# A layer norm's variance sums and a scan's output products, moved on TensorE into the visit of the next round's key norm

## The chip, the cores and the metric

The kernel runs on one core of one Trainium2 chip. The metric is the device time of one execution in microseconds (us). In the profile the engines are PE (TensorE's matmuls), PEld (its weight loads), DVE (VectorE), ACT (ScalarE), POOL (GpSimd) and SP (SyncE, which here issues most of the DMAs).

## The reference

One layer works on 256 tokens of width 2048 in float32. A root-mean-square norm, one wide input projection, three branches, a gated merge, an output projection and a last norm:

```python
h = rmsnorm(x, norm_w[l])
p = h @ w_in[l]                                  # 2048 x 17552 weights
oa = rwkv7_branch(pa, ...)                       # first scan, 16 heads of 64
ob = mamba2_branch(pb, ...)                      # second scan, 16 heads of 64
oc = short_conv_branch(pc, ...)
yb = jnp.einsum('btnw,nwd->btnd', o, w_branch[l])
merged = jnp.sum(sigmoid(gates) * yb, axis=2)
x = x + merged @ w_out[l]
return rmsnorm(x, final_norm_w)
```

The lines of the branches that the change touches are these. In the first scan the key is normed by head, and the decay and `a` come from small products of rank 64. Its output goes through a layer norm by head:

```python
log_w = -jax.nn.softplus(-(w0 + jnp.tanh(dw) @ w2)) - 0.5
a = jax.nn.sigmoid(a0 + da @ a2)
kh = kk / jnp.maximum(jnp.sqrt(jnp.sum(kk * kk, axis=-1, keepdims=True)), 1e-12)
...
var = jnp.mean(jnp.square(y - mean), axis=-1, keepdims=True)
yn = (y - mean) * lax.rsqrt(var + RW_LN_EPS)
```

In the second scan the output product is

```python
y_diag = jnp.einsum('bcgjls,bcsgjp->bclgjp', scores[:, :, :, None] * seg, xc)
```

## The kernel before

Every float32 weight is split into two parts, `whi` and `wlo` (`fp32r`), and TensorE multiplies the activations by both. ScalarE writes `whi` (L454), VectorE then writes `wlo` as the difference (L848), and TensorE needs both. The weights come in chunks of 512 input rows by 256 columns (1 MB of `raw` for two column tiles, by DMAs of SP) through a ring of four slots. ScalarE may overwrite a slot when TensorE has used the chunk four before (`chunk_used`), and TensorE starts a chunk when VectorE has split it (`lo_done`).

The middle of the kernel is eight rounds `j`, one for each pair of heads. A round is 40 *slots* `t` of half a chunk each: in a slot TensorE does four pairs of a 512-column matmul (L1353) and a 256-column matmul (L1356). Chunk c of a round is used in slots 2c and 2c+1. All four engines have the order of their work written out by hand, slot by slot, in `main(j, last)`: `for t in range(SLOTS)` with `if t == ...` blocks. The last round has 12 chunks of its own, and from its slot 24 on TensorE works on the gates' matmuls in the same list of slots.

At the end of some slots TensorE interrupts this stream for the small float32 products of the scans. The text calls this a *visit*. The waits for a visit's operands stand ahead of the slot's last matmul (`ready_behind`). Three visits matter:

- the visit behind slot 28 (`t == V_VAR`): four products with `head1` give the layer norm's variance sums (L1680, `var_mm`), and four give the second scan's output (L1687 and L1688, `yb_mm`).
- the visit behind slot 33 (all rounds but the last): `norm_and_logits(j + 1, 7)` gives the sums of the next round's key norm (L1379, `kk_mm`) and its two rank products (L1383 and L1384, `lora_mm`).
- the visit behind slot 4 of the next round: transposes and scores, which wait for `prod_ok` of VectorE (L1051 to L1065).

What follows from them on the other engines is: ScalarE's root of the variance (L718 and L720, `var_rt`), VectorE's reciprocal of it (L1206) and the three operations that end the first scan's output (L1212, L1215 and L1217); VectorE's second scan output (L1189, `ob_d`, and L1192); VectorE's floor of the key sums (L887 and L889, `kk_max`), ScalarE's root of them (L496, `kk_rt`), VectorE's reciprocal (L894) and GpSimd's product (L397, `kh`); ScalarE's two tanh and the shift to sigmoids (L501, L502 and L505, `sig_wa`), VectorE's running sum over them (L899) and GpSimd's second product (L402). ScalarE's low copies are L467, VectorE's folds L854. Root and tanh lie in different function tables of ScalarE, so the stream holds a table load ahead of L718 and one ahead of L501.

VectorE's splits stand at even slots: in slot t the split of the chunk that TensorE uses from slot t + 4 on. The split of slot 36 is thus for the next round's slot 0, and the split of slot 38 for its slot 2.

## Time and profile before

| what | before |
| --- | --- |
| median of 3 runs | 1118.74 us (1118.48 to 1118.74) |
| span of the profiled execution | 1119.5 us |
| PE busy | 1106.4 us (99%) |
| PEld busy | 923.2 us (82%) |
| DVE busy | 802.8 us (72%) |
| ACT busy | 611.5 us (55%) |
| POOL busy | 44.4 us (4%) |
| PE's granted clock | 9 or more tenths of full speed in every slice |

The profiled execution's own time is the span of 1119.5 us, 0.7 us above the median of the runs. Busy shares are means over the whole kernel. In the rounds (110 to 655 us) VectorE is busier than 72%: 102.8 to 105.4 us of each 120 us between 120 and 600 us.

### The profile page before, as it was taken

The page shows a single profiled execution, that of the slowest core. Times are in us where ns is not written, and L with a number is a line of the kernel's source. Part 1 is how long each engine was busy: PE and PEld are TensorE (multiplying, and loading weights), DVE is VectorE, ACT ScalarE, POOL GpSimd, SP SyncE. Part 2 cuts the span into 40 slices and gives each one's busy share as a digit, 9 for nine tenths or more (in the row PEclk, how much of TensorE's full clock was granted, in tenths as well). Part 3 has the DMA queues.
Part 4 walks back from the last instruction along what each step waited for, and adds up shares of the span by engine and source line. Part 5 has one row for each costly group of instructions (what it writes and reads, how often), then busy time and mean ns, then how long its engine had stood idle before and what let it go on. Part 6 is the DMA issues. An engine that isn't in the chain of part 4 may idle for free.

```text
span 1119.5 us, 23001 instructions
## 1 busy us (share of the span) xinstructions
PE 1106.4 (99%) x8054; PEld 923.2 (82%) x8054; DVE 802.8 (72%) x1243; ACT 611.5 (55%) x931; POOL 44.4 (4%) x72
## 2 busy tenths in 40 slices
PE   8999999999999999999999999999999999999997
PEld 6888888888888888888888788888888888888885
DVE  4788889888897988879888857545555555556564
ACT  5656576565756657566565645444344444435443
POOL 3000000000000000000000030000000000000000
PEclk9999999999999999999999999999999999999999
DMA  7666656566465564756556464766666576657663
GB/s 199 188 170 170 176 136 174 158 169 165 131 172 161 157 176 124 192 146 173 145 156 182 141 203 151 225 191 196 196 189 192 164 225 192 199 182 279 200 194 107
DMA packets 254412, 197.25 MB, mean 176 GB/s; under 512 B 23095, under 2 KB 206624, under 8 KB 253856
## 3 DMA queue, kind: packets, MB, share of 16 engines
q1 hardware_dynamic: 251604, 195.81, 60.2%
q10 hardware_dynamic: 2764, 0.85, 0.3%
q8 instruction: 27, 0.44, 0.2%
q14 instruction: 17, 0.14, 0.0%
HBM read 193.71 MB, written 2.11 MB: 175 GB/s over the span
## 4 chain that ended last, share of the span: by engine, by line
PE 98%; DMA 0%; ACT 0%; SPq 0%; DVE 0%; issue 0%
PE ps L1353 31%; PE ps L1356 15%; PE ps L1452 12%; PE ps L1454 12%; PE ps L1453 12%; PE ps L1739 3%; PE ps L1738 3%; PE ps L1740 3%; PE ps L1486 1%; PE ps L1663 1%; PE ps L1336 1%; PE ps L1522 0%; PE ps L1383 0%; DMA o<-in_x 0%; PE ps L1623 0%; PE ps L1687 0%
## 5 line engine op out<-in xcount | busy, mean ns | idle before, releaser
L848 DVE TENSOR_TENSOR wlo<-raw,whi 128x1024 fp32r<-128x1024 f32 (+1 forms) x356 | 437.4, 1241 | 215.0 <-ACT whi L454 212.9
L1353 PE MATMUL ps<-hx,whi 128*128 128x512 f32 (+1 forms) x1440 | 522.9, 405 | 0.0
L454 ACT ACTIVATE whi<-raw 128x1024 fp32r<-128x1024 f32 (+1 forms) x356 | 370.3, 1051 | 252.7 <-PE ps L1454 178.7
L1356 PE MATMUL ps<-hx,wlo 128*128 128x256 f32 (+1 forms) x1440 | 404.1, 281 | 0.0
L1353 PEld LDWEIGHTS ps<-hx,whi 128*128 128x128 f32 (+1 forms) x1440 | 269.1, 187 | 70.2 <-issue 5.4
L1356 PEld LDWEIGHTS ps<-hx,wlo 128*128 128x128 f32 (+1 forms) x1440 | 270.8, 188 | 0.4
L1452 PE MATMUL ps<-whi,hx 128*128 128x512 f32 x384 | 150.3, 391 | 0.0
L1454 PE MATMUL ps<-whi,hx 128*128 128x512 f32 x384 | 149.5, 389 | 0.0
L1453 PE MATMUL ps<-wlo,hx 128*128 128x512 f32 x384 | 149.4, 389 | 0.0
L1452 PEld LDWEIGHTS ps<-whi,hx 128*128 128x128 f32 x384 | 72.1, 188 | 15.0 <-issue 0.2
L1454 PEld LDWEIGHTS ps<-whi,hx 128*128 128x128 f32 x384 | 72.1, 188 | 15.0
L1453 PEld LDWEIGHTS ps<-wlo,hx 128*128 128x128 f32 x384 | 72.1, 188 | 14.8
L1454 PE MATMUL ps<-whi,olo 128*128 128x512 f32 x192 | 74.7, 389 | 0.0
L1452 PE MATMUL ps<-whi,ohi 128*128 128x512 f32 x192 | 74.7, 389 | 0.0
L1453 PE MATMUL ps<-wlo,ohi 128*128 128x512 f32 x192 | 74.7, 389 | 0.0
L1738 PE MATMUL ps<-whi,hx 128*128 128x512 f32 x128 | 50.0, 390 | 0.0
L1740 PE MATMUL ps<-whi,hx 128*128 128x512 f32 x128 | 49.8, 389 | 0.0
L1739 PE MATMUL ps<-wlo,hx 128*128 128x512 f32 x128 | 49.8, 389 | 0.0
L1453 PEld LDWEIGHTS ps<-wlo,ohi 128*128 128x128 f32 x192 | 36.0, 188 | 7.5
L1452 PEld LDWEIGHTS ps<-whi,ohi 128*128 128x128 f32 x192 | 36.0, 188 | 7.5
L1454 PEld LDWEIGHTS ps<-whi,olo 128*128 128x128 f32 x192 | 36.0, 188 | 7.4
L467 ACT ACTIVATE lots<-ps 128x256 f32<-128x256 f32 x48 | 17.5, 382 | 39.5 <-issue 20.1
(281 smaller groups left out, 1040.3 us busy)
## 6 DMA issues: line engine op xcount, KB each, us to landing
raw<-in_w_in SPq DMA_DIRECT2D x548, 256.0 KB, 3.2
raw<-in_w_branch SPq DMA_DIRECT2D x96, 256.0 KB, 3.8
raw<-in_w_out SPq DMA_DIRECT2D x64, 256.0 KB, 3.6
o<-in_x SPq DMA_DIRECT2D x3, 1024.0 KB, 6.1
acb<-acs_rows SPq DMA_DIRECT2D x7, 256.0 KB, 3.3
out_y<-lots SPq DMA_DIRECT2D x5, 256.0 KB, 2.6
o<-in_x SPq DMA_DIRECT2D x2, 512.0 KB, 5.3
lots<-in_final_norm_w SPq DMA_DIRECT2D x1, 1024.0 KB, 10.2
```

The lines of the kernel that those rows point to most:

```text
L454: sc.activation(whi[:, slot, :, 0:width], raw[:, slot, :, 0:width], ACT.Copy).then_inc(hi_done, 1)
L467: sc.activation(dst, ps[:, bank + t, T:2 * T], ACT.Copy).then_inc(low_out, 1)
L848: tt(wlo[:, slot, :, 0:width], raw[:, slot, :, 0:width], whi[:, slot, :, 0:width].bitcast(F32), ALU.subtract).then_inc(lo_done, 1)
L1336: return mm(ps[:, X_BANK[k % 6], b * P:(b + 1) * P], xtok[:, b, k * P:(k + 1) * P], rdiag[:, b, :], start=True, stop=True)
L1353: mm(ps[0:rows, bank, :], whi[:, slot, k, wcol], hx[:, kt].rearrange("p a t -> p (a t)"), start=first, stop=False, skip_group_check=True)
L1356: return mm(ps[0:rows, bank, 0:T], wlo[:, slot, k, wcol], hhi[:, kt, :], start=False, stop=last, skip_group_check=True)
L1452: mm(dst, xh[:, kt, r], whi_o[:, slot, k, :], start=kt == 0, stop=False)
L1453: mm(dst, xh[:, kt, r], wlo_o[:, slot, k, :], start=False, stop=False)
L1454: op = mm(dst, xl[:, kt, r], whi_o[:, slot, k, :], start=False, stop=kt == 2 * nq - 1)
L1738: mm(dst, hhi[:, kt, r], whi_o[:, y % RING, k, :], start=kt == 0, stop=False)
L1739: mm(dst, hhi[:, kt, r], wlo_o[:, y % RING, k, :], start=False, stop=False)
L1740: op = mm(dst, hlo[:, kt, r], whi_o[:, y % RING, k, :], start=False, stop=kt == KT - 1)
```

## The change

The constant `V_VAR` goes from 28 to 33, and the call of `norm_and_logits(j + 1, 7)` moves behind the products of `V_VAR`. So TensorE has one visit behind slot 33 in place of two behind slots 28 and 33. In it the variance sums come first, then the second scan's output products, then the next round's key sums and rank products.

```diff
@@
-V_VAR = V_ST + NC
+V_VAR = 33
@@ half_logits (ScalarE)
-                sc.activation(tanhs[:, 1, :], C[:, 0:T], ACT.Tanh, scale=0.5,
+                sc.activation(tanhs[:, 1, :], C[:, T:2 * T], ACT.Tanh, scale=0.5,
@@ main (ScalarE)
                     if t == V_VAR + 1:
                         act.wait_ge(s["var_mm"], j + 1)
+                        if not last:
+                            act.wait_ge(s["lora_mm"], j + 2)
                         sc.activation(nrm[:, 0:P], C[:, 0:P], ACT.Sqrt, scale=1.0 / 64, bias=eps3[:, 1:2])
                         for e in range(2):
-                            op = sc.activation(nrm[side(e), P:T], B[side(1 - e), P:T], ACT.Sqrt, scale=1.0 / 64,
+                            op = sc.activation(nrm[side(e), P:T], A[side(1 - e), T:T + P], ACT.Sqrt, scale=1.0 / 64,
                                                bias=eps3[side(e), 1:2])
@@
                     if t == 35 and not last:
                         kk_root(j + 1)
+                        act.wait_ge(s["ob_d"], j + 1)
                         half_logits(j + 1)
@@ kk_floor (VectorE)
-                    op = ts(ksq[side(e), P:T], ps[side(1 - e), bank, T:T + P], 1e-24, None, ALU.max)
+                    op = ts(ksq[side(e), P:T], ps[side(1 - e), bank, 0:P], 1e-24, None, ALU.max)
@@ main (VectorE)
-                    if t == 32:
+                    if t == V_VAR + 3:
                         dve.wait_ge(s["var_rt"], j + 1)
                         v.reciprocal(rin, nrm).then_inc(s["ln_v"], 1)
@@
-                    if t == 34:
+                    if t == V_VAR + 4:
                         dve.wait_ge(s["ln_v"], j * 3 + 1)
                         tt(yo, yc, rin, ALU.mult).then_inc(s["ln_v"], 1)
@@ main (TensorE)
                     if t == V_VAR:
                         pe.wait_ge(s["ysq_ok"], j + 1)
-                    if t == 33 and not last:
+                    if t == V_VAR and not last:
                         pe.wait_ge(s["kk_sq"], j + 2)
-                        pe.wait_ge(s["var_rt"], j + 1)
-                        pe.wait_ge(s["ob_d"], j + 1)
@@
-                    if t == 33 and not last:
-                        norm_and_logits(j + 1, 7)
@@
                         op.then_inc(s["yb_mm"], 1)
+                        if not last:
+                            norm_and_logits(j + 1, 7)
```

The places of the sums in PSUM move with it (the second halves go to other banks), so that the four groups of products can stand side by side. No instruction is added or removed on any engine but a few register instructions. Since the blocks of ScalarE and VectorE are tied to `V_VAR`, their instructions move too: ScalarE's roots of the variance to slot 34, VectorE's second scan output to slot 34, its reciprocal to slot 36 and the three operations behind it to slot 37.

On TensorE, in a round but the last, this stood around the visit behind slot 33 before (L1379 are the key sums, L1383 and L1384 the rank products):

```order
L1353 MATMUL ps<-hx,whi 128x512
L1501 REGISTER_ALU
L1356 MATMUL ps<-hx,wlo 128x256 [waits ob_d,var_rt,kk_sq]
L1379 MATMUL ps<-lots,head 64x128 x4
L1382 ISA
L1383 MATMUL ps<-lr,lorat 128x256 [waits lora_in]
L1384 MATMUL ps<-lr,lorat 128x256
L1362 REGISTER_ALU
```

and this stands there now (L1679 are the variance sums, L1686 and L1687 the second scan's output products, L1382 the key sums, L1386 and L1387 the rank products):

```order
L1356 MATMUL ps<-hx,whi 128x512
L1504 REGISTER_ALU [waits ysq_ok]
L1359 MATMUL ps<-hx,wlo 128x256 [waits kk_sq]
L1679 MATMUL ps<-lots,head 64x128 x4
L1686 MATMUL ps<-lots 64x256 [waits seg_g,xst_ok]
L1687 MATMUL ps<-lots 64x128
L1686 MATMUL ps<-lots 64x256
L1687 MATMUL ps<-lots 64x128
L1382 MATMUL ps<-lots,head 64x128 x4
L1385 ISA
L1386 MATMUL ps<-lr,lorat 128x256 [waits lora_in]
L1387 MATMUL ps<-lr,lorat 128x256
```

The eight matmuls of the visit behind slot 28 came in ahead of the others, and two waits of the visit are gone.

On ScalarE, at slots 34 and 35 (the first row is the split of slot 34, L496 the root of the key sums, L501 the first tanh):

```order
 L454 ACTIVATE whi<-raw 128x1024 [waits chunk_used]
-L495 REGISTER_ALU
+L719 REGISTER_ALU [waits var_mm]
+L720 ACT_TABLE_LOAD
+L720 ACTIVATE lots<-ps,eps 128x128 [waits lora_mm]
+L722 ACTIVATE lots<-ps,eps 64x128 x2
 L496 ACTIVATE lots<-lots 128x256 [waits kk_max]
-L501 REGISTER_ALU [waits lora_mm]
+L501 REGISTER_ALU [waits lora_mm,ob_d]
 L501 ACT_TABLE_LOAD
 L501 ACTIVATE lots<-ps,halfb 128x256
```

The table load and the three roots of the variance came in between the split and the root of the key sums; the tanh also wait for `ob_d` now.

On VectorE, at slots 34 to 38, this stood before (L1212 to L1217 end the first scan's output, L894 is the reciprocal of the key norm, L899 the running sum, L848 the splits of slots 34, 36 and 38):

```order
L848 TENSOR_TENSOR wlo<-raw,whi 128x1024 [waits hi_done]
L1212 TENSOR_TENSOR lots<-lots 128x256 [waits ln_v]
L1215 ISA [waits bon_b,ln_v]
L1215 SCALAR_TENSOR_TENSOR lots<-lots,prm 128x256
L1217 REGISTER_ALU [waits ln_v]
L1217 SCALAR_TENSOR_TENSOR o<-lots 128x256
L894 RECIPROCAL lots<-lots 128x256 [waits kk_rt]
L899 SCALAR_TENSOR_TENSOR lots<-restart,lots 128x256 [waits sig_wa]
L847 REGISTER_ALU
L848 TENSOR_TENSOR wlo<-raw,whi 128x1024 [waits hi_done]
L847 REGISTER_ALU
L848 TENSOR_TENSOR wlo<-raw,whi 128x1024 [waits hi_done]
```

and this stands there now (L897 and L902 are the reciprocal and the running sum, L851 the splits of slots 36 and 38, L1209 the reciprocal of the variance's root, L1215 to L1220 the end of the first scan's output):

```order
L897 RECIPROCAL lots<-lots 128x256 [waits kk_rt]
L902 SCALAR_TENSOR_TENSOR lots<-restart,lots 128x256 [waits sig_wa]
L850 REGISTER_ALU
L851 TENSOR_TENSOR wlo<-raw,whi 128x1024 [waits hi_done]
L1209 RECIPROCAL lots<-lots 128x256 [waits var_rt]
L1215 TENSOR_TENSOR lots<-lots 128x256 [waits ln_v]
L1218 ISA [waits bon_b,ln_v]
L1218 SCALAR_TENSOR_TENSOR lots<-lots,prm 128x256
L1220 REGISTER_ALU [waits ln_v]
L1220 SCALAR_TENSOR_TENSOR o<-lots 128x256
L850 REGISTER_ALU
L851 TENSOR_TENSOR wlo<-raw,whi 128x1024 [waits hi_done]
```

Between the splits of slots 36 and 38, which stood next to each other, there are now a reciprocal and three more operations.

## Rows read from the trace of the kernel before

**Rows 1.** The page, part 4: the chain that ended last, by engine.

```profile
PE 98%; DMA 0%; ACT 0%; SPq 0%; DVE 0%; issue 0%
```

**Rows 2.** Timeline (start us, length us, engine, line), PE, visit behind slot 28, round 1.

```profile
221.85 0.28 PE L1356 MATMUL ps<-hx,wlo 128*128 128x256 f32 x1
...
222.92 0.39 PE L1688 MATMUL ps<-lots 128*64 128x128 f32 x4
223.25 0.50 PE L1353 MATMUL ps<-hx,whi 128*128 128x512 f32 x1
223.58 0.28 PE L1356 MATMUL ps<-hx,wlo 128*128 128x256 f32 x1
```

**Rows 3.** Timeline, PE, visit behind slot 33 of the same round.

```profile
230.29 0.28 PE L1356 MATMUL ps<-hx,wlo 128*128 128x256 f32 x1
230.50 0.45 PE L1379 MATMUL ps<-lots,head 64*64 64x128 f32 x8
...
231.85 0.28 PE L1356 MATMUL ps<-hx,wlo 128*128 128x256 f32 x1
```

**Rows 4.** Timeline, PE, first matmuls of the next round's slots 0 and 2.

```profile
240.10 0.43 PE L1353 MATMUL ps<-hx,whi 128*128 128x512 f32 x1
...
242.95 0.40 PE L1353 MATMUL ps<-hx,whi 128*128 128x512 f32 x1
```

**Rows 5.** Timeline, ACT, slots 29 to 36 of the same round.

```profile
222.32 1.28 ACT L718 ACT_TABLE_LOAD   x1
...
224.76 1.06 ACT L454 ACTIVATE whi<-raw 128x1024 fp32r<-128x1024 f32 x1
226.37 0.39 ACT L467 ACTIVATE pq<-ps 128x256 f32<-128x256 f32 x1 [0.55 <-PE ps L1356]
...
231.14 1.04 ACT L454 ACTIVATE whi<-raw 128x1024 fp32r<-128x1024 f32 x1
233.40 0.42 ACT L496 ACTIVATE lots<-lots 128x256 f32<-128x256 f32 x1 [1.22 <-DVE lots L889]
...
236.00 0.72 ACT L505 ACTIVATE lots<-lots,eps 128x512 f32<-128x512 f32 x1
236.63 1.04 ACT L454 ACTIVATE whi<-raw 128x1024 fp32r<-128x1024 f32 x1
```

**Rows 6.** Timeline, DVE, slots 29 to 35 of the same round.

```profile
223.47 0.48 DVE L1189 SCALAR_TENSOR_TENSOR lots<-lots,dskh,ps 128x256 f32<-128x256 f32 x1 [0.25 <-PE ps L1688]
...
226.99 0.42 DVE L854 TENSOR_TENSOR pq<-ps,pq 128x256 f32<-128x256 f32 x1
...
232.48 0.28 DVE L887 TENSOR_SCALAR lots<-ps 128x128 f32<-128x128 f32 x1
...
233.40 1.23 DVE L848 TENSOR_TENSOR wlo<-raw,whi 128x1024 fp32r<-128x1024 f32 x1
234.54 0.42 DVE L1212 TENSOR_TENSOR lots<-lots 128x256 f32<-128x256 f32 x1
...
236.07 1.75 DVE L894 RECIPROCAL lots<-lots 128x256 f32<-128x256 f32 x1
237.73 0.63 DVE L899 TENSOR_TENSOR_SCAN lots<-restart,lots 128x256 f32<-128x256 f32 x1
```

**Rows 7.** Timeline, DVE, splits of slots 36 and 38, same round.

```profile
238.28 1.70 DVE L848 TENSOR_TENSOR wlo<-raw,whi 128x1024 fp32r<-128x1024 f32 x1
239.90 1.76 DVE L848 TENSOR_TENSOR wlo<-raw,whi 128x1024 fp32r<-128x1024 f32 x1
```

**Rows 8.** Timeline, POOL, the same stretch.

```profile
237.96 0.93 POOL L397 TENSOR_TENSOR lots<-lots 128x256 f32<-128x256 f32 x1 [24.67 <-DVE lots L894]
238.97 1.60 POOL L402 TENSOR_TENSOR lots<-lots 128x256 f32<-128x256 f32 x1
```

**Rows 9.** Timeline, DVE, next round: start of the products for the slot 4 visit, and their fold.

```profile
242.72 0.34 DVE L1051 TENSOR_SCALAR lots<-lots,prm 128x256 f32<-128x256 f32 x1
...
244.97 0.42 DVE L854 TENSOR_TENSOR pq<-ps,pq 128x256 f32<-128x256 f32 x1
```

More of the change, by code:

```diff
@@ L1372, in half_chunk, with norm_and_logits @@
                     op.then_inc(chunk_used, 1)
-            def norm_and_logits(j, bank):
+            def norm_and_logits(j, at):
                 for h in range(2):
                     for e in range(2):
-                        op = mm(ps[side(e ^ h), bank if h else 5, h * T:h * T + P], head1[side(e), side(e)],
+                        op = mm(ps[side(e ^ h), at if h else 5, 0:P], head1[side(e), side(e)],
                                 ksq[side(e), h * P:h * P + P], start=True, stop=True)
@@ L1383, in norm_and_logits @@
                 mm(A[:, 0:T], lorat[0:64, 0, :], lr[0:64, :], start=True, stop=True)
-                mm(C[:, 0:T], lorat[64:128, 1, :], lr[64:128, :], start=True, stop=True).then_inc(s["lora_mm"], 1)
+                mm(C[:, T:2 * T], lorat[64:128, 1, :], lr[64:128, :], start=True, stop=True).then_inc(s["lora_mm"], 1)
             for c in range(PRE):
@@ L1679, in main @@
                             for e in range(2):
-                                op = mm(ps[side(e ^ h), 6 - h, h * P:h * P + P], head1[side(e), side(e)],
+                                op = mm(ps[side(e ^ h), 4 if h else 6, h * T:h * T + P], head1[side(e), side(e)],
                                         ysq[side(e), h * P:h * P + P], start=True, stop=True)
```

## The prediction

> **What bounds the kernel now.** I read the page first. Its chain of waits is TensorE alone, 98% of the span [rows 1], so only what makes TensorE's stream longer or shorter counts, or what makes it wait. Then I read TensorE's timeline around the two visits that the change joins [rows 2, 3]. In the stream a pair of matmuls takes 2.85 / 8 = 0.36 us: slots 0 and 2 begin 2.85 us apart, which is eight pairs [rows 4]. A slot is 1.42 us. A visit costs what lies between the last 256-column matmul ahead of it and the first behind it, less one pair. That is 223.58 - 221.85 - 0.36 = 1.37 us behind slot 28 [rows 2] and 231.85 - 230.29 - 0.36 = 1.20 us behind slot 33 [rows 3]. The pair behind a visit is longer than others (0.33 us between its two matmuls, 223.25 to 223.58), and this belongs to the price.
>
> The last view is the two feeding engines from slot 29 to the next round's slot 2 [rows 5 to 7], with GpSimd beside them [rows 8]. It shows that VectorE is not far ahead. The split of slot 36, for TensorE's next slot 0, runs from 238.28 to 239.98 [rows 7]. TensorE begins that slot at 240.10 [rows 4], 0.12 us later. I take 0.12 us as the lead that a slot needs at the least. The split of slot 38, for slot 2, ends at 239.90 + 1.76 = 241.66, and slot 2 begins at 242.95: 1.29 us of lead, 1.17 us of them spare. This is the cover to watch, as the change puts four VectorE operations ahead of that split.
>
> **The change part by part.** All times below are on the clock of the round shown.
>
> *The joined visit.* The eight matmuls of each old visit are all still there. What goes is one entry and one exit. From the last pair to L1688 takes 222.92 - 221.85 = 1.07 us, from L1688 to what follows it 0.33 us [rows 2]. From the key sums to the second matmul behind the visit it takes 231.85 - 230.50 = 1.35 us [rows 3]. The joined visit costs 1.07 + 0.33 + 1.35 - 0.36 = 2.39 us against 1.37 + 1.20 = 2.57 us. It saves 0.18 us in each of seven rounds. The step from L1688 to the key sums isn't in the trace. If it costs as little as the entry from the stream, 230.50 - 230.29 = 0.21 us [rows 3], the saving is 0.30 us. If the new switch costs as much as the one that goes, the saving is nothing. I take 0.18 us, since what leads out of L1688 is known (0.33 us), and keep 0 and 0.30 us. In the last round the visit only moves, at its old price, for nothing.
>
> *Where TensorE then is.* From slot 29 to slot 33 it runs 1.37 us earlier. From slot 34 on it is only 0.18 us earlier, so slot 2 of the next round should begin at 242.95 - 0.18 = 242.77, and its split has to be done by 242.65.
>
> *ScalarE.* It loses the table load and roots of slot 29 (222.32 to 224.76, 2.44 us) and gets them back in slot 34. Its low copy of slot 31 waited for TensorE (226.37), so it comes at 226.37 - 1.37 = 225.00. VectorE's fold followed at 226.99, 0.20 us later than it could (226.37 + 0.39 + 0.03), since a split stood ahead of it [rows 5, 6]. That split is done long before now. So the split of slot 34 starts at 231.14 - 1.37 - 0.20 = 229.57 and ends at 230.61. TensorE's visit lasts until about 231.4, later than this, but the first root only follows its table load (230.61 + 1.3 = 231.9), so it doesn't wait. The roots are done at 230.61 + 2.44 = 233.05. The root of the key sums starts there, where it used to start at 233.40 because VectorE's floor was late (1.22 us of waiting). The sigmoids follow 2.60 us behind it, at 235.65 instead of 236.00, and ScalarE's split of slot 36 runs from 236.28 to 237.32. So the 2.44 us fit into the old wait and the earlier start. ScalarE is 0.35 us early, not late.
>
> *The new wait for `ob_d`.* ScalarE waits for it ahead of the tanh's table load, which would start at 233.05 + 0.44 = 233.49. The key sums start at 228.92 + 1.07 + 0.33 = 230.32 and take 0.45 us, to 230.77. The floor takes 233.40 - 232.48 = 0.92 us, the split behind it 234.54 - 233.40 = 1.14 us, and L1189 0.48 us [rows 6]. With 0.1 us from TensorE to VectorE that ends at 233.4. It is a near thing, 0.1 us, and costs nothing by this count. Queued behind the wait on ScalarE are the tanh, the sigmoids and the splits, so each 0.1 us that it is late would move all below by as much.
>
> *VectorE.* Behind L1189 come L1192 and the key norm's reciprocal. L1189 starts at 230.87 + 0.92 + 1.14 = 232.93, L1192 0.65 us behind it (224.12 - 223.47) and takes 0.42 us, so the reciprocal (1.75 us) runs from 234.0 to 235.75 at the latest. VectorE then waits for the sigmoids, 235.65 + 0.72 = 236.37, about 0.6 us. The time that it waits here is time that the moved operations don't use, as they stand behind it. The running sum ends near 237.1. The split of slot 36 can start when ScalarE's half is there, at 237.35.
>
> *GpSimd.* Its two products fall in the same stretch. Before, the first ran from 237.96 to 238.89 [rows 8], and the split that began at 238.28 ended at 239.98, which is 1.08 us behind that product's end. The second ended at 240.57, and the next split ended at 241.66, again 1.09 us behind. So a split that comes while a product runs does its work after it. Now the first product runs from 235.9 for some 0.7 us, the second gets its turn behind the running sum, at 237.1, and ends near 237.7. The split of slot 36 then ends at 237.7 + 1.08 = 238.8, far ahead of its slot (240.10). Without the collision it would be 238.6.
>
> *What now stands ahead of the split of slot 38.* The reciprocal of the root (1.75 us as L894, issued 0.08 us before the split ends) ends at 240.47. The three operations behind it wait for it, and take 236.07 - 234.54 = 1.53 us to the next [rows 6]. So the split of slot 38 starts at 242.0 and, with 1.23 us as in slot 34, since no product disturbs it, ends at 243.25. It is needed at 242.65. TensorE waits 0.60 us at slot 2, in each of the seven rounds.
>
> *Whether it spreads.* The split of slot 0 follows at once and has until slot 4, 2.8 us later. The products for the visit behind slot 4 take from 242.72 to 244.97 + 0.08 [rows 9], 2.33 us. Now they start at 244.3 and end at 246.6. That visit began three slots behind 242.95, at 247.2, and now begins at 247.6. Of 2.1 us of lead 1.0 us is left. Nothing more is lost.
>
> *The sum.* 0.60 - 0.18 = +0.42 us a round, times seven = +2.9 us. The profiled execution's 1119.5 us would become 1122.4 us, and the median of 1118.74 us, which lies 0.7 us below it, 1121.7 us.
>
> **Bounds.** The stall is the end of a chain of some thirty steps between waits. Each is read to 0.02 us, so I give it 0.2 us for that. Without the collision with GpSimd it is 0.2 us less. If the last operations wait for each other less than L1212 to L1217 did, another 0.1 us less. If `ob_d` is 0.2 us late it is 0.2 us more, and if two splits collide as before (0.5 us each) one more 0.3 us. The stall lies between 0.1 and 1.1 us, and with the saving of 0.30 or 0 us a round changes by -0.2 to +1.1 us. Seven rounds make -1.4 to +7.7 us.
>
> **The rivals.**
>
> *A, the stall is there but small.* VectorE comes 0.3 us earlier or more, by fewer collisions and a cheaper switch. Then a round gains or loses between 0 and 0.3 us, and the whole 0 to 2.1 us: 1118.7 to 1120.8 us. For it: the two bounds above. Against it: the chain was counted with the shortest steps that the trace has. Chance 0.24.
>
> *B, no stall, the other side.* The saving alone, 7 x 0.18 = 1.3 us, or 7 x 0.30 = 2.1 us with the cheap switch: 1116.6 to 1117.4 us. The point that decides is whether VectorE's split of slot 38 ends before 242.65. It would if VectorE were let go of the sigmoids' wait 0.6 us earlier, thus if ScalarE's roots took their place ahead of slot 34. For it: VectorE idles 0.6 us just ahead. Against it: ScalarE has no other gap, since its low copies hang on TensorE. Chance 0.09, with 0.04 of it faster by more than can be told.
>
> *C, a larger stall.* The visit behind slot 4 has 1.0 us of lead left for `prod_ok` of 2.1 us, and TensorE's queue may want it earlier than the visit. If so, 0.5 to 1 us a round comes on top: 3.5 to 7 us, to 1125 to 1129 us. Chance 0.08.
>
> *D, each switch of ScalarE's table costs more than its load.* Then the chain would be longer by that for both loads between slot 34 and the sigmoids. In the trace the load of 222.32 and the three roots are over at 224.76 [rows 5]. Of these 2.44 us the load is 1.28 us, which leaves 1.16 us for three roots, less than three of the 0.42 us of the key sums' root. So a load costs what its row says. A second 1.28 us in each of the two would make the stall 2.6 us longer, and the time 18 us: 1140 us. Chance 0.02. (The Trainium skill's page "ScalarE: Activation LUTs", section "What ACT_TABLE_LOAD costs", counts a drain of about 1380 ns beside each load of about 1283 ns. By that page's figure this rival would be the forecast, an estimate of 2 x 1.38 us a round. The load agrees with the row, the drain isn't in it.)
>
> **How the numbers follow.** My forecast, a stall that leaves +0.3 to +0.8 us a round, has 0.57. A has 0.24, B 0.09, C 0.08, D 0.02. The predicted time is that of the forecast, 1121.7 us. Runs of this kernel can tell 0.2% from no change, 2.2 us, that is 1116.5 to 1121.0 us. The forecast reaches from 1120.8 to 1124.3 us, and nearly all of it lies beyond 1121.0: 0.55 slower, 0.02 same. C and D are slower, A and most of B the same. This makes 0.65 slower, 0.31 same, 0.04 faster. For 8 in 10 the range takes the forecast whole, A from 1118.7 on, and part of C: 1118.6 to 1125.0 us.
>
> **What would show it.** In the changed kernel's trace, one visit behind slot 33 of about 2.4 us, and none behind 28. ScalarE's table load right behind the split of slot 34, and its root of the key sums without a wait. VectorE idle for about 0.6 us ahead of the running sum. The split of slot 38 ending some 0.1 us before the first matmul of slot 2, and that matmul 0.6 us late, where the split had 1.29 us of lead before. I am wrong if the weight loads of slot 2 don't wait for it, if slot 0 or the visit behind slot 4 is late instead, or if the joined visit is as long as the two were.

## The result, and the profile after

The changed kernel takes 1128.08 us (median of 5 runs, 1127.85 to 1128.38), and the kernel before took 1118.74 us on the same chip (5 runs, 1118.48 to 1119.77). The ratio is 1.0081, with a 95% interval of 1.0070 to 1.0092: slower by 9.3 us. The forecast was 1121.7 us with a range up to 1125.0 us, so the sign was right, and the size was a third of what came.

The page of the changed kernel, parts 1, 4 and 5 (in part 5 busy time, mean ns | idle before and its releaser):

```profile
span 1126.4 us, 23001 instructions
...
PE 1104.1 (98%) x8054; PEld 920.7 (82%) x8054; DVE 801.7 (71%) x1243; ACT 610.5 (54%) x931; POOL 40.6 (4%) x72
...
PE 86%; DVE 6%; ACT 4%; issue 2%; DMA 0%; SPq 0%; DVEq 0%; ACTq 0%
...
L1356 PE MATMUL ps<-hx,whi 128*128 128x512 f32 (+1 forms) x1440 | 520.4, 403 | 3.0 <-DVE wlo L851 2.9
```

The chain of waits was TensorE alone [rows 1]. Now 6% of it are VectorE's and 4% ScalarE's, so TensorE waits for a chain that runs through both. One such wait is in the last row: 2.9 us in all ahead of L1356, for the split L851.

The spans of the two profiles differ by 6.9 us, less than the medians. The profiled execution of before reached the first 32-row matmul of the rounds 2.5 us later than that of after (132.87 and 130.37 us). The change isn't the reason. Between 14 and 16 us TensorE's granted clock was 0.50 in the profile of before, the lower of its two levels (1.2 in place of 2.4 GHz), and 1.00 in that of after throughout the first 30 us. From 10 to 14 us, as it began to fall, TensorE was busy for 2.1 us in the one profile and for 2.5 us in the other. The slices of 28 us on the page hide it. So I compare rounds. From that matmul to the same one of the next round it took 68.35 to 68.48 us before (68.43 on the mean), and 69.76 to 69.83 us now (69.78). Seven rounds are 479.0 us before and 488.4 us now: 9.4 us, the whole result.

In what follows the clock of after is 1.20 us early against that of before: the matmul ahead of the old visit stood at 221.85 [rows 2] and stands at 220.65. TensorE of after, from there through the joined visit (timeline; start us, length us, engine, line):

```profile
220.65 0.28 PE L1359 MATMUL ps<-hx,wlo 128*128 128x256 f32 x1
...
227.59 0.28 PE L1359 MATMUL ps<-hx,wlo 128*128 128x256 f32 x1
227.79 0.45 PE L1679 MATMUL ps<-lots,head 64*64 64x128 f32 x8
...
228.98 0.45 PE L1382 MATMUL ps<-lots,head 64*64 64x128 f32 x8
229.36 0.48 PE L1386 MATMUL ps<-lr,lorat 64*128 64x256 f32 x1
...
230.33 0.28 PE L1359 MATMUL ps<-hx,wlo 128*128 128x256 f32 x1
```

There is one visit in place of two, and it costs 230.33 - 227.59 - 0.35 = 2.39 us. That is the figure forecast, and 0.19 us less than the two visits together. Slots 29 to 33 hold 20 pairs from 220.65 to 227.59, 0.347 us each; before they ran at 0.353 us (19 pairs from 223.58 to 230.29) [rows 2, 3]. This second gain, 0.12 us a round, was not foreseen.

VectorE and ScalarE of after, behind slot 34 (in brackets the idle time just before, and who ended it):

```profile
231.57 0.47 DVE L1192 SCALAR_TENSOR_TENSOR lots<-lots,dskh,ps 128x256 f32<-128x256 f32 x1
...
232.54 1.75 DVE L897 RECIPROCAL lots<-lots 128x256 f32<-128x256 f32 x1
235.17 0.69 DVE L902 TENSOR_TENSOR_SCAN lots<-restart,lots 128x256 f32<-128x256 f32 x1 [0.88 <-ACT lots L505]
236.12 1.35 DVE L851 TENSOR_TENSOR wlo<-raw,whi 128x1024 fp32r<-128x1024 f32 x1 [0.26 <-ACT whi L454]
237.40 1.74 DVE L1209 RECIPROCAL lots<-lots 128x256 f32<-128x256 f32 x1
...
240.36 0.43 DVE L1220 SCALAR_TENSOR_TENSOR o<-lots 128x256 f32 x1
240.70 1.22 DVE L851 TENSOR_TENSOR wlo<-raw,whi 128x1024 fp32r<-128x1024 f32 x1
...
244.90 0.42 DVE L1068 SCALAR_TENSOR_TENSOR lots<-lots 128x256 f32<-128x256 f32 x1
...
245.57 1.22 DVE L851 TENSOR_TENSOR wlo<-raw,whi 128x1024 fp32r<-128x1024 f32 x1
246.70 0.48 DVE L884 SCALAR_TENSOR_TENSOR lots<-pq,prm,lots 128x256 f32<-128x256 f32 x1
```

```profile
229.37 1.28 ACT L720 ACT_TABLE_LOAD   x1
230.66 0.37 ACT L720 ACTIVATE lots<-ps,eps 128x128 f32<-128x128 f32 x1
...
231.81 0.42 ACT L496 ACTIVATE lots<-lots 128x256 f32<-128x256 f32 x1
232.24 1.28 ACT L501 ACT_TABLE_LOAD   x1
233.54 0.48 ACT L501 ACTIVATE lots<-ps,halfb 128x256 f32<-128x256 f32 x1
...
234.41 0.72 ACT L505 ACTIVATE lots<-lots,eps 128x512 f32<-128x512 f32 x1
```

The root of the key sums (L496) has lost its wait of 1.22 us [rows 5]. VectorE waits 0.88 us for the sigmoids, then the four moved operations stand between the splits of slots 36 and 38, and the second split ends at 241.92.

The two places where TensorE then waits, the start of slot 2 and the visit behind slot 4 (TensorE, after):

```profile
241.28 0.28 PE L1359 MATMUL ps<-hx,wlo 128*128 128x256 f32 x1
241.98 0.50 PE L1356 MATMUL ps<-hx,whi 128*128 128x512 f32 x1 [0.42 <-DVE wlo L851]
242.31 0.28 PE L1359 MATMUL ps<-hx,wlo 128*128 128x256 f32 x1
...
246.20 0.28 PE L1359 MATMUL ps<-hx,wlo 128*128 128x256 f32 x1
247.24 0.33 PE L1551 MATMUL ps<-ident,lots 128*128 128x128 f32 x1 [0.75 <-DVE lots L884]
```

Slot 2 should start 0.12 us behind the last matmul, at 241.40, and starts at 241.98: 0.58 us of waiting, and 0.10 us more since the pair behind a wait is longer (0.33 us between its matmuls, not 0.23). The visit behind slot 4 should start at 246.32 and starts at 247.24. The row names who it waited for: L884, the shift of the value, which ended at 247.18. The products of `prod_ok` ended with L1068 at 245.32, long before. This visit has two waits, and unlike the waits for `ysq_ok` and `kk_sq` at slots 28 and 33 they stand behind the slot's last matmul (cut from the kernel before, the same in the changed one):

```python
                    if t == 4:
                        pe.wait_ge(s["prod_ok"], j + 1)
                        pe.wait_ge(s["shifted"], j * 4 + 3)
```

The list of the visits ahead of the prediction names only the first of them. The same visit in the kernel before (VectorE, then TensorE):

```profile
246.43 0.48 DVE L881 SCALAR_TENSOR_TENSOR lots<-pq,prm,lots 128x256 f32<-128x256 f32 x1
```

```profile
247.07 0.28 PE L1356 MATMUL ps<-hx,wlo 128*128 128x256 f32 x1
247.19 0.27 PE L1552 MATMUL ps<-ident,lots 128*128 128x128 f32 x1
```

There the shift ended at 246.91 and TensorE's last matmul stood at 247.07: 0.16 us to spare, and no wait. The visit, from the matmul ahead of it to the second one behind it less a pair, costs 3.11 us now against 2.13 us.

So this round's account is: joined visit -0.19, faster pairs -0.12, a small wait at the start of slot 0 gone -0.05, slot 2 +0.68, visit behind slot 4 +0.97. The sum is +1.29 us, and this round grew by 1.30 us (68.47 to 69.77).

### The profile page after: what moved, and what is told of

Same layout as the page of the kernel before. It is cut to its first block, busy times and chain, and to the rows that moved or that the text cites. A ratio compares the mean times of both kernels' runs of the same rounds, so it can differ in the third digit from the quotient of the medians.

```text
span 1126.4 us, 23001 instructions
## 1 busy us (share of the span) xinstructions
PE 1104.1 (98%) x8054; PEld 920.7 (82%) x8054; DVE 801.7 (71%) x1243; ACT 610.5 (54%) x931; POOL 40.6 (4%) x72
## 4 chain that ended last, share of the span: by engine, by line
PE 86%; DVE 6%; ACT 4%; issue 2%; DMA 0%; SPq 0%; DVEq 0%; ACTq 0%
PE ps L1356 24%; PE ps L1359 12%; PE ps L1455 12%; PE ps L1457 12%; PE ps L1456 12%; PE ps L1741 3%; PE ps L1740 3%; PE ps L1739 3%; DVE wlo L851 2%; ACT whi L454 1%; DVE lots L1209 1%; ACT L720 1%; ACT L501 1%; PE ps L1489 1%; PE ps L1662 1%
## 5 line engine op out<-in xcount | busy, mean ns | idle before, releaser
L851 DVE TENSOR_TENSOR wlo<-raw,whi 128x1024 fp32r<-128x1024 f32 (+1 forms) x356 | 432.5, 1226 | 207.2 <-ACT whi L454 204.7
L1356 PE MATMUL ps<-hx,whi 128*128 128x512 f32 (+1 forms) x1440 | 520.4, 403 | 3.0 <-DVE wlo L851 2.9
L1356 PEld LDWEIGHTS ps<-hx,whi 128*128 128x128 f32 (+1 forms) x1440 | 268.8, 187 | 72.9 <-DVE wlo L851 5.2
L479 ACT ACTIVATE lots<-pq,omm 128x256 f32<-128x256 f32 x32 | 16.1, 506 | 52.1 <-DVE pq L857 52.1
```

The lines of the kernel that those rows point to most:

```text
L479: sc.activation(qq[:, w, :], pq[:, w, 1:1 + T], ACT.Copy, scale=omm[:, bass.ds(j + w * CT, 1)]).then_inc(s["qq_ok"], 1)
L851: tt(wlo[:, slot, :, 0:width], raw[:, slot, :, 0:width], whi[:, slot, :, 0:width].bitcast(F32), ALU.subtract).then_inc(lo_done, 1)
L1356: mm(ps[0:rows, bank, :], whi[:, slot, k, wcol], hx[:, kt].rearrange("p a t -> p (a t)"), start=first, stop=False, skip_group_check=True)
```

## The experiments

All these kernels do the whole of the reference's work, and two of them one matmul more. Line numbers differ by a few between kernels. "Before" is the kernel before on the same chip. A wait's size at the visit behind slot 4 is the visit's cost less 2.13 us. Times of two traces are compared from the first 32-row matmul of the round shown, which stands at 201.34 us before and at 200.14 us in the changed kernel.

**The tail behind the split.** The changed kernel, with VectorE's reciprocal and the three operations moved behind the split of slot 38.

```diff
-                    if t == V_VAR + 3:
+                    if t == 38:
                         dve.wait_ge(s["var_rt"], j + 1)
                         v.reciprocal(rin, nrm).then_inc(s["ln_v"], 1)
-                    if t == V_VAR + 4:
+                    if t == 39:
```

> The changed kernel with VectorE's reciprocal of the variance's root and the three operations that end the first scan's output behind the split of slot 38 (slots 38 and 39) instead of ahead of it. The split of slot 38 then comes 3.3 us earlier, and TensorE doesn't wait at the next round's slot 2. Theory 1 (both stalls are one backlog of VectorE, which ends where the products and the value shift for the visit behind slot 4 end): this end doesn't move, the 0.68 us saved at slot 2 come back as a longer wait ahead of the visit (1.6 us instead of 0.97 us), and the time stays at 1128 us (1127 to 1129). Rival (two waits that add up, each with its own cause): 0.68 us a round are gone, 1123.3 us.

Measured 1129.22 us (4 runs, 1128.95 to 1130.3; before 1118.78), ratio 1.0093 [1.0076, 1.0110]. VectorE, then TensorE at the visit behind slot 4:

```profile
239.04 1.74 DVE L1209 RECIPROCAL lots<-lots 128x256 f32<-128x256 f32 x1
...
247.39 0.48 DVE L884 SCALAR_TENSOR_TENSOR lots<-pq,prm,lots 128x256 f32<-128x256 f32 x1
```

```profile
246.03 0.28 PE L1359 MATMUL ps<-hx,wlo 128*128 128x256 f32 x1
247.93 0.33 PE L1551 MATMUL ps<-ident,lots 128*128 128x128 f32 x1 [1.62 <-DVE lots L884]
```

The split of slot 38 is done when the reciprocal starts, at 239.1, and slot 2 starts without a wait. The visit then costs 3.97 us, 1.84 us more than before (1.6 us of waiting were expected). The stall at slot 2 was no loss of its own: with it taken away TensorE comes to the next wait earlier and waits there longer. What counts is when the shift ends: 47.22 us behind the round's first 32-row matmul (247.87 - 200.65), where it was 47.04 us in the changed kernel (247.18 - 200.14), and the round is 69.91 us where it was 69.78.

**VectorE's order alone.** The kernel before, both visits in their old places, with only the reciprocal and the three operations put where the change puts them.

```diff
-                    if t == 32:
+                    if t == 36:
                         dve.wait_ge(s["var_rt"], j + 1)
                         v.reciprocal(rin, nrm).then_inc(s["ln_v"], 1)
@@
-                    if t == 34:
+                    if t == 37:
                         dve.wait_ge(s["ln_v"], j * 3 + 1)
                         tt(yo, yc, rin, ALU.mult).then_inc(s["ln_v"], 1)
```

> The kernel before with VectorE's part of the change alone: the reciprocal of the variance's root in slot 36 and the three operations behind it in slot 37 (before in slots 32 and 34). TensorE keeps its two visits and ScalarE its order. Theory 1 (the loss is VectorE's order, with the same work ahead of the products of the visit behind slot 4 and a wait for the sigmoids that nothing fills): about 0.85 us a round lost, nearly all of it ahead of that visit and next to nothing at slot 2, 1124.7 us (1123 to 1127). Rival (the loss comes from the joined visit and from ScalarE's roots and table load in slot 34, not from VectorE's order): within 1 us of 1118.7 us.

Measured 1127.8 us (1127.58 to 1129.34), ratio 1.0082 [1.0066, 1.0099], all of the loss. VectorE, then TensorE:

```profile
246.73 0.48 DVE L881 SCALAR_TENSOR_TENSOR lots<-pq,prm,lots 128x256 f32<-128x256 f32 x1
```

```profile
241.68 0.28 PE L1356 MATMUL ps<-hx,wlo 128*128 128x256 f32 x1
242.01 0.50 PE L1353 MATMUL ps<-hx,whi 128*128 128x512 f32 x1
242.35 0.28 PE L1356 MATMUL ps<-hx,wlo 128*128 128x256 f32 x1
...
246.17 0.28 PE L1356 MATMUL ps<-hx,wlo 128*128 128x256 f32 x1
247.27 0.33 PE L1552 MATMUL ps<-ident,lots 128*128 128x128 f32 x1 [0.82 <-DVE lots L881]
```

The first 32-row matmul of this round stands at 200.24 us, so TensorE comes to slot 2 0.30 us later than in the changed kernel (41.44 us behind it against 41.14), and the stall there is 0.21 us and not 0.58. But the shift ends at nearly the same time (46.97 us against 47.04), and so does the wait behind slot 4. The round is 69.72 us against 69.78. I had expected 1124.7 us, 0.85 us a round with next to nothing of it at slot 2. The stall at slot 2 cost 0.31 us and the visit, at 3.17 us, 1.04 us. Once TensorE waits for VectorE in every round, the length of VectorE's chain sets the round, and what TensorE saves elsewhere only makes it wait longer. Neither the joined visit nor ScalarE's roots in slot 34 are needed for the loss.

**The visit split in two.** The changed kernel, with only the transpose of `kd` and the scores behind `prod_ok`, and the wait for the shift behind the scores, ahead of the other three transposes.

```diff
                         pe.wait_ge(s["prod_ok"], j + 1)
-                        pe.wait_ge(s["shifted"], j * 4 + 3)
-                        for b in range(2):
-                            tr(ps[:, 6 + b, 0:P], kd[:, b * P:(b + 1) * P], ident[:])
-                            tr(ps[:, 6 + b, P:2 * P], bd[:, b * P:(b + 1) * P], ident[:])
+                        tr(ps[:, 6, 0:P], kd[:, 0:P], ident[:])
                         scores()
+                        pe.wait_ge(s["shifted"], j * 4 + 3)
+                        tr(ps[:, 6, P:2 * P], bd[:, 0:P], ident[:])
+                        tr(ps[:, 7, 0:P], kd[:, P:2 * P], ident[:])
+                        tr(ps[:, 7, P:2 * P], bd[:, P:2 * P], ident[:])
```

> The changed kernel with the order inside TensorE's visit behind slot 4 changed: one transpose (waits for prod_ok), the scores, then the wait for the value shift, the other three transposes and the products that read the shifted values. Theory 1 (the visit is late because its first matmul waits for the value shift): the visit starts when TensorE gets there, about 0.9 us earlier, and finds the shift done when it comes to the second wait; two more switches between full and 64-row matmuls cost 0.2 to 0.4 us. Net 0.6 us a round, 4 us in all: 1124 us (1122 to 1125.5). Theory 2 (the queue wants prod_ok some 1.9 us ahead): nothing is gained and the switches cost, 1129 us or more.

Measured 1123.35 us (1122.93 to 1124.65; before 1118.45), ratio 1.0044 [1.0028, 1.0061]. TensorE:

```profile
240.72 0.28 PE L1359 MATMUL ps<-hx,wlo 128*128 128x256 f32 x1
241.42 0.50 PE L1356 MATMUL ps<-hx,whi 128*128 128x512 f32 x1 [0.42 <-DVE wlo L851]
...
245.65 0.28 PE L1359 MATMUL ps<-hx,wlo 128*128 128x256 f32 x1
245.77 0.27 PE L1549 MATMUL ps<-ident,lots 128*128 128x128 f32 x1
...
247.00 0.33 PE L1552 MATMUL ps<-ident,lots 128*128 128x128 f32 x1
```

```profile
246.15 0.48 DVE L884 SCALAR_TENSOR_TENSOR lots<-pq,prm,lots 128x256 f32<-128x256 f32 x1
```

The visit starts at once behind the slot's last matmul, so `prod_ok` was not what it waited for. The shift ends only at 246.63, 0.86 us behind the visit's start. The visit costs 2.44 us in place of 3.11, and the round is 69.10 us. This is the direct proof for the shift: with its wait moved behind the scores 0.67 us a round went. What is left above 2.13 us, 0.31 us, isn't a wait by the rows, and goes with the new order of the visit's products. The stall at slot 2 is still 0.58 + 0.10 us.

**Both.** The split visit together with the tail behind the split.

> The visit split as above, and in addition VectorE's reciprocal and the three operations behind the split of slot 38, which by itself gave nothing. Theory 1: with nothing waiting at slot 2 and the value shift wanted 1.4 us later, both stalls go but for about 0.3 us in the middle of the visit: 1120.5 us (1119 to 1122). Theory 2: the visit waits for prod_ok 1.9 us after it comes, 1130 us or more.

Measured 1122.43 us (6 runs, 1122.31 to 1123.86), ratio 1.0037 [1.0025, 1.0050], 1.9 us above my figure and outside my range. Slot 2 doesn't wait, but the visit costs 3.0 us: its second part waits 0.56 us for the shift, which the row names again (L1552 at 246.76, 0.48 us idle, L884). The round is 68.95 us. As in the first experiment, most of what the first wait gave up the second took.

**The wait filled.** The changed kernel, with the reciprocal in the time in which VectorE waits for the sigmoids, and the three operations behind the split of slot 38.

```diff
-                    if t == V_VAR + 3:
-                        dve.wait_ge(s["var_rt"], j + 1)
-                        v.reciprocal(rin, nrm).then_inc(s["ln_v"], 1)
-                    if t == V_VAR + 4:
+                    if t == 39:
@@
-                    if t == 35 and not last:
-                        kk_recip(j + 1)
-                        decays(j + 1)
+                    if t == 35:
+                        if not last:
+                            kk_recip(j + 1)
+                        dve.wait_ge(s["var_rt"], j + 1)
+                        v.reciprocal(rin, nrm).then_inc(s["ln_v"], 1)
+                        if not last:
+                            decays(j + 1)
```

> The changed kernel with TensorE and ScalarE as they are, and two moves on VectorE: the reciprocal of the variance's root goes into slot 35, between the key norm's reciprocal and the running sum, where VectorE waited 0.9 us for the sigmoids, and the three operations that end the first scan's output go behind the split of slot 38. Theory 1 (one backlog, of which the idle wait for the sigmoids is a part): the products for the visit end 1.3 us earlier than in the changed kernel, no stall at slot 2, 0.2 us or less at the visit. What is left is the joined visit's saving: 1117.5 us (1116.5 to 1119). Rival (the time hangs on how much is ahead of the split of slot 38 alone): as the run with the tail behind the split, 1129 us.

Measured 1118.04 us (10 runs, 1117.8 to 1120.63; before 1118.45), ratio 0.9999 [0.9989, 1.0009]. VectorE:

```profile
232.58 1.70 DVE L1223 RECIPROCAL lots<-lots 128x256 f32<-128x256 f32 x1
234.19 0.75 DVE L902 TENSOR_TENSOR_SCAN lots<-restart,lots 128x256 f32<-128x256 f32 x1
```

The reciprocal stands where VectorE was idle. Its waits of 0.88 and 0.26 us ahead of the running sum and the split of slot 36 are gone, and that split takes 1.20 us in place of 1.35, as GpSimd's second product is over (at 234.39, and the split starts at 234.86). These 1.3 us are nearly what the round lost, and the round is back. The visit behind slot 4 costs 2.39 to 2.42 us, so 0.27 us of its wait is left, and the round is 68.34 us on the mean against 68.43.

**The shift first.** The last kernel, with VectorE's split of slot 2 moved behind the shift of slot 3.

```diff
-                    if t % 2 == 0 and t // 2 < nchunks and t not in (V_ST, V_ST + 2):
+                    if t % 2 == 0 and t // 2 < nchunks and t not in (2, V_ST, V_ST + 2):
@@
                     if t == 3:
                         shift(j, 2)
+                        split_lo(base + 1 + AHEAD, (1 + AHEAD) % RING)
```

> The kernel that fills the wait for the sigmoids, with one more move on VectorE: in the next round the value shift (L884) comes ahead of the split of slot 2 instead of behind it. In that kernel the visit behind slot 4 still waited 0.25 us for the shift, and the shift could end 0.24 us earlier. Theory 1 (the visit waits for the value shift and for nothing else): the wait goes, 0.24 us a round, 1.7 us in all: 1116.4 us (1115.8 to 1117.3), below the kernel before. Rival (the shift isn't what the visit waits for): no change, 1118.0 us.

Measured 1117.54 us (10 runs, 1116.26 to 1118.17; before 1118.66), ratio 0.9982 [0.9972, 0.9991]: faster than both kernels, by 0.18%. VectorE, then TensorE:

```profile
244.46 0.48 DVE L884 SCALAR_TENSOR_TENSOR lots<-pq,prm,lots 128x256 f32<-128x256 f32 x1 [0.81 <-ACT lots L479]
```

```profile
244.91 0.28 PE L1361 MATMUL ps<-hx,wlo 128*128 128x256 f32 x1
245.03 0.30 PE L1553 MATMUL ps<-ident,lots 128*128 128x128 f32 x1
```

TensorE's visit starts at once and costs 2.14 to 2.19 us. Rounds are 68.11 us, 0.32 us shorter than before. Seven such rounds give 2.2 us, and the runs show 1.1 us; 1116.4 us were expected. The rest seems to lie ahead of the rounds. In this profile they begin at 131.40 us, and 507.6 us follow the last round's first 32-row matmul in the profiles of both kernels. By that a run of before with its median span of 1116.9 us would begin them at 130.3 us, an estimate. This part differs between executions: the first 32-row matmul stood between 130.1 and 131.4 us in eleven traces of this study, and at 132.9 us in the two in which the granted clock fell early on.

**The pace of the pairs.** The other experiments ask why slots 29 to 33 ran faster. In both kernels the pairs ahead of them, behind a visit that ends with full-array float32 products, ran at 0.347 us, and the long stretches behind visits that end with products on half of the array's rows or columns, or on a quarter of the array, at 0.353 us. The first test adds one full-array float32 matmul (128 rows, 128 columns), whose result nobody reads, to the end of the visit behind slot 28 of the kernel before:

```diff
                         op.then_inc(s["yb_mm"], 1)
+                        mm(A[:, 0:P], st[:, 3].rearrange("p e n -> p (e n)"),
+                           yz[:, 2:4, CL:2 * CL], start=True, stop=True)
```

> The kernel before with one more float32 matmul of 128 by 128 over all rows and columns (stationary: a state; into a free bank) at the end of the visit behind slot 28, which ended with matmuls of 64 columns. It computes nothing that is used. Question: the pairs of the stream run at 0.347 us from slot 26 to this visit and at 0.353 us behind it. Theory P (the kind of the last float32 matmul sets the pace of the pairs behind it): 0.347 us for the 19 pairs behind the visit. Rival (something else does): 0.353 us as before. The added matmul itself costs 0.2 us a round, 1.7 us in all.

One run, 1121.89 us. From 223.86 to 230.10 there are 18 pairs at 0.347 us, where they took 0.353 us before:

```profile
223.86 0.27 PE L1356 MATMUL ps<-hx,wlo 128*128 128x256 f32 x1
...
230.10 0.27 PE L1356 MATMUL ps<-hx,wlo 128*128 128x256 f32 x1
```

The visit costs 0.22 us more, and the rounds are 68.50 us on the mean against 68.43. The pace thus doesn't come from the stream. Most of the 3.4 us by which this run is longer than the median of before lies ahead of the rounds: they begin at 132.90 us, and the granted clock was 0.83 between 10 and 20 us, as in the profile of before. The next four put the same idea to use. The rank products, which use half of the rows, were widened to all 128 (what the other half adds is zero), first in the fastest version and then in the kernel before; in the former VectorE's second half of the second scan's output also moved, to slot 36.

```diff
-                mm(A[:, 0:T], lorat[0:64, 0, :], lr[0:64, :], start=True, stop=True)
-                mm(C[:, T:2 * T], lorat[64:128, 1, :], lr[64:128, :], start=True, stop=True).then_inc(s["lora_mm"], 1)
+                mm(A[:, 0:T], lorat[:, 0, :], lr[:, :], start=True, stop=True)
+                mm(C[:, T:2 * T], lorat[:, 1, :], lr[:, :], start=True, stop=True).then_inc(s["lora_mm"], 1)
```

> The kernel with the shift first, with two more edits: the two rank products of the joined visit contract over all 128 rows (the other halves of the weights are zeros) instead of two halves side by side, so that the visit ends with matmuls of the full array; and VectorE's last product of the second scan goes from slot 34 to slot 36, so that it doesn't wait 0.15 us for its own input there. Theory P (the pairs behind a visit run at 0.347 us if it ended with a full-array matmul, at 0.353 us if it didn't): the 43 pairs up to the visit behind slot 4 take 0.28 us less, VectorE's move gives it as much room, and the visit itself costs the same within 0.2 us. 1114.6 us (1113.8 to 1116.5). If the pace stays at 0.353 us, 1116.4 us or, with longer rank products, up to 1117.5 us.

> The kernel before with the rank products over all 128 rows and nothing else. Theory P: the pairs from slot 34 to slot 4 run at 0.347 us and take 0.28 us less. But the value shift of the visit behind slot 4 ends only 0.16 us before TensorE comes to it in the kernel before, so by theory 1 no more than 0.16 us a round can be gained, and a new wait of 0.1 us or more stands ahead of that visit: 1117.6 us (1117.0 to 1118.5). Rival (no such edge in the kernel before): the whole 0.28 us, 1116.5 us.

Measured 1119.44 us (1119.12 to 1120.29), ratio 1.0006 [0.9997, 1.0016], in the fastest version, and 1118.91 us (1118.64 to 1119.54), ratio 1.0000 [0.9990, 1.0009], in the kernel before. Both missed, the first by 4.8 us, the second by 1.3 us. The price was wrong in both: the two products on halves of the rows run beside each other, the two full ones one behind the other, and the visit costs 0.23 us more (2.63 against 2.39 us, 1.43 against 1.20). In the kernel before the pace did follow (43 pairs at 0.347 us, -0.28 us), so a round gained 0.06 us (68.37 us against 68.43), too little to be told in the runs' times, and too little to reach the 0.16 us that the shift has to spare there. In the joined visit it didn't: the pairs stayed at 0.353 us, and rounds are 68.44 us.

The next test swaps the two rank products of the joined visit in the first of these two kernels:

> The kernel of the run before last, with all 128 rows in both rank products, and these two in the other order: the product into the second half of its bank first, the one into the first half last. In the full-row version of the changed order the pairs behind the joined visit stayed at 0.353 us, in the full-row version of the kernel before they ran at 0.347 us; the last rank product went into the second half of a bank in the one and into the first half in the other. Theory 1 (where the last matmul of the visit writes decides the pace): pairs behind the joined visit at 0.347 us, the round 0.25 us shorter than 68.45 us, the time about 1117.8 us. Theory 2 (something else, such as what the visit holds or when it ends, decides): pairs at 0.353 us, rounds of 68.45 us, 1119.4 us as before the swap.

```diff
-                mm(A[:, 0:T], lorat[:, 0, :], lr[:, :], start=True, stop=True)
-                mm(C[:, T:2 * T], lorat[:, 1, :], lr[:, :], start=True, stop=True).then_inc(s["lora_mm"], 1)
+                mm(C[:, T:2 * T], lorat[:, 1, :], lr[:, :], start=True, stop=True)
+                mm(A[:, 0:T], lorat[:, 0, :], lr[:, :], start=True, stop=True).then_inc(s["lora_mm"], 1)
```

One run, 1119.15 us, rounds of 68.43 us. The pairs stay at 0.353 us (31 pairs from 229.75 to 240.71), so where the last product writes isn't what decides here.

The last test adds one full-array matmul of 128 columns to the end of the joined visit of the fastest version:

> The fastest version (shift ahead of the split) with one matmul more at the end of the joined visit: all 128 rows and 128 columns, into the second half of a bank; its result is read by nobody. It costs about 0.22 us by the run with such a matmul behind slot 28. If a full-array matmul in the last place sets the pace, the pairs behind the visit run at 0.347 us (43 pairs, -0.28 us) and the round is 68.05 us against 68.11. If the pace doesn't follow it, the pairs stay at 0.353 us and the round is 68.33 us.

```diff
-                mm(C[:, T:2 * T], lorat[64:128, 1, :], lr[64:128, :], start=True, stop=True).then_inc(s["lora_mm"], 1)
+                mm(C[:, T:2 * T], lorat[64:128, 1, :], lr[64:128, :], start=True, stop=True)
+                mm(A[:, T + P:2 * T], lorat[:, 0, :], lr[:, 0:P], start=True, stop=True).then_inc(s["lora_mm"], 1)
```

One run, 1116.73 us (before 1118.72), rounds of 68.10 us against 68.11: no gain. Here the pace follows again (31 pairs from 229.19 to 239.94, 0.347 us each), at 0.22 us for the extra matmul.

```profile
229.19 0.28 PE L1361 MATMUL ps<-hx,wlo 128*128 128x256 f32 x1
...
239.94 0.28 PE L1361 MATMUL ps<-hx,wlo 128*128 128x256 f32 x1
```

Three visits that were given a full-array matmul at their end turned the pace to 0.347 us, and two didn't. And it takes no visit to turn it: in the run with VectorE's order alone the 31 pairs ahead of the stall at slot 2 ran at 0.353 us, and the 11 behind it (242.35 to 246.17) at 0.347 us, while the longer stall of the changed kernel left it at 0.353 us. What decides it stays open. It is a matter of 0.1 to 0.3 us a round.

## Why the prediction was wrong

The steps up to the stall held. The prediction's times, less 1.20 us, stand beside the measured ones:

| step | predicted | measured |
| --- | --- | --- |
| joined visit costs | 2.39 | 2.39 |
| table load for the roots starts | 229.41 | 229.37 |
| root of the key sums starts | 231.85 | 231.81 |
| `ob_d` is there | 232.2 | 232.04 |
| running sum starts | 235.17 | 235.17 |
| split of slot 36 ends | 237.6 | 237.47 |
| split of slot 38 ends | 242.05 | 241.92 |
| slot 2 due | 241.57 | 241.40 |
| slot 2 late by | 0.60 | 0.58, and 0.10 behind it |
| products of `prod_ok` end | 245.4 | 245.32 |
| visit behind slot 4 due | 246.4 | 246.32 |
| that visit late by | 0 | 0.92, cost +0.97 |

That the stall at slot 2 came out within 0.02 us is in part luck: its split ended 0.13 us earlier than counted, slot 2 was due 0.17 us earlier, and the two nearly cancel.

**The step that failed is "Whether it spreads".** It counted only `prod_ok` for the visit behind slot 4, found 1.0 us of lead left, and said that nothing more is lost. The visit also waits for `shifted`, VectorE's shift of the value in slot 3, which stands behind the products, a fold and a split. In the kernel before that shift ended 0.16 us ahead of TensorE's last matmul (246.91 and 247.07). The prediction's own figures, with this row of before beside them, would have given the wait: everything on VectorE from the split of slot 38 on is later by 246.6 - 245.05 = 1.55 us, so the shift ends at 248.46 on the clock of before, for a visit due at 247.6. That is 0.86 us more a round, 6.0 us in all, and with it the forecast would have been 1127.7 us. The split visit shows the cause: with this one wait moved 0.67 us a round were gone, and the visit began at once, with the shift still to come.

**The terms of the sum.** The saving of 0.18 us was 0.19. The stall of 0.60 us was 0.68, as the longer pair behind a stall was left out. The faster pairs (0.12 us) and the old wait of 0.05 us at slot 0 were not in the sum, and were of the other sign. The missing term was 0.97 us.

**The way of counting.** The sum added stalls to savings, as if each stood alone. The order alone and the tail behind the split show that it isn't so: TensorE coming to slot 2 0.30 us later, or being freed of the whole stall there, did not make the round longer in the one case or shorter in the other (69.72 and 69.91 us against 69.78), since the shift's end set it.

**The rivals.** A and B expected less than the forecast, and fell. C named this visit and 1125 to 1129 us, and the size is that, but its cause, `prod_ok` wanted earlier, isn't what happened: `prod_ok` was 1.0 us ahead, as predicted. D fell: behind the load at 229.37, of 1.28 us, the root starts at 230.66, and the next load ends at 233.52 with the tanh at 233.54. No drain of the size on the Trainium skill's page "ScalarE: Activation LUTs", section "What ACT_TABLE_LOAD costs", is to be seen there.

**GpSimd.** The split of slot 36 ran into the second product as counted:

```profile
235.28 1.11 POOL L402 TENSOR_TENSOR lots<-lots 128x256 f32<-128x256 f32 x1
```

The product ended at 236.39 and the split at 237.47, again 1.08 us behind [rows 7, 8]. The Trainium skill's page "SBUF — State Buffer", section "SBUF: two separate sides", says that such operations of VectorE and GpSimd take a shared pair of ports by a lock held for a whole instruction; the three cases here agree with that.

## What to carry to other kernels

When an engine's queue is made later, list every wait that any other engine has on it from there on, with its spare time, and not only the one nearest to the change: here a shift, the third operation behind the products that were counted, had 0.16 us to spare and cost more than the stall that was counted. When several waits hang on one chain, their prices don't add up: find the last of them, since it sets the round, and take work off the chain ahead of it or put work into the chain's own waits. Removing an earlier stall alone moves it to the later one.

## What the runs showed of the hardware

A pair of the same two matmuls runs at 0.347 or at 0.353 us, for a whole stretch of 11 to 55 pairs. In the rounds read it changed behind a visit or behind a stall. What chooses it isn't known. A single full-array matmul of 128 columns at the visit's end turned it to 0.347 us (from 0.353) in two kernels, at a price of 0.22 us; two of 256 columns did so in one kernel and not in two others. One stall of 0.21 us turned it to 0.347 us without a visit, and one of 0.58 us didn't.

Two float32 products on the two halves of the array's rows overlap, and cost 0.23 us less together than the same two on all rows (a visit of 1.20 against 1.43 us).

A short fall of the granted clock early in an execution can hide behind a mean: 0.50 between 14 and 16 us in the profile of before, in a kernel whose mean clock was 0.997 in this profile and in that of the changed kernel alike. The two profiles of thirteen that show a fall between 10 and 20 us (0.83 on the mean of these 10 us) began the rounds at 132.9 us, the eleven others between 130.1 and 131.4 us.
